# Reordering the pieces of a pipelined softmax step: older scaling and reciprocals ahead of the newest minimum and exponentials

## The edit

Within each step of the list, the pieces `probs` (item s-3) and `inverses` (item s-2) now stand ahead of `exps` (item s-1). The pieces themselves, the buffers and TensorE's own order are the same.

```diff
         if step < n and (here == "B" or step % 2 == 0):
             put("scores", *items[step])
+        if 0 <= step - 3 < n:
+            put("probs", *items[step - 3])
+        if 0 <= step - 2 < n:
+            put("inverses", *items[step - 2])
         if 0 <= step - 1 < n:
             put("exps", *items[step - 1])
-        if 0 <= step - 2 < n:
-            put("inverses", *items[step - 2])
-        if 0 <= step - 3 < n:
-            put("probs", *items[step - 3])
         if 0 <= step - 5 < n and items[step - 5][1] % 2 and items[step - 5][2] == 3:
             kd, h, _ = items[step - 5]
             put("pv", kd, h // 2)
```

## The program it belongs to

```python
def probs(q, k):                                   # kind B, per block of 128 queries
    s = jnp.einsum('bqhd,bkhd->bhqk', sl(q), k) * scale + bias
    return jax.nn.softmax(jnp.where(causal, s, -jnp.inf), axis=-1)
a = probs(q1, k1) - lam * probs(q2, k2)
return jnp.einsum('bhqk,bkhd->bqhd', a, v)
...
s = jnp.einsum('bqhd,bkhd->bhqk', qs, k) * scale   # kind C, per block
p = jax.nn.softmax(jnp.where(causal, s, -jnp.inf), axis=-1)
return jnp.einsum('bhqk,bkhd->bqhd', p, v)
```

## Baseline

| | before |
|---|---|
| median of 3 runs | 2933.22 us (2933.20 to 2933.54) |
| the profiled execution's own time | 2934.33 us |
| span in the profile | 2932.2 us |
| PE (TensorE matmul) busy | 2900.4 us, 99% |
| PEld (TensorE weight load) busy | 2474.8 us, 84% |
| DVE (VectorE) busy | 1953.8 us, 67% |
| ACT (ScalarE) busy | 1285.1 us, 44% |
| POOL (GpSimd) busy | 271.5 us, 9% |
| granted TensorE clock, mean | 0.999 |
| share of PE in the chain that ended last | 93% |

### Its profile

How to read it: one execution, slowest core, us unless ns; L and a number is a source line. 1 busy time by engine, 2 the same in 40 slices (tenths; PEclk the granted TensorE clock), 3 DMA queues, 4 the chain that set the end, 5 groups by cost and what they waited for, 6 DMA issues and landing times.

```text
span 2932.2 us, 39072 instructions
## 1 busy us (share of the span) xinstructions
PE 2900.4 (99%) x16334; PEld 2474.8 (84%) x16334; DVE 1953.8 (67%) x2860; ACT 1285.1 (44%) x1988; POOL 271.5 (9%) x222
## 2 busy tenths in 40 slices
PE   8999999999999999999999999999999999999998
PEld 6766899977667999979999998888888888889997
DVE  4576777864757677685646556667777793577675
ACT  4554354434635454463324244443343325354444
POOL 0232000030230000110000000100101021000000
PEclk9999999999999999999999999999999999999999
DMA  5114424441124323212121213121212133322232
GB/s 193 45 56 168 158 98 160 155 164 65 44 103 155 105 101 108 95 72 87 58 72 66 72 65 108 58 90 57 94 47 94 49 117 129 121 85 98 101 108 80
DMA packets 45200, 285.81 MB, mean 97 GB/s; under 512 B 5151, under 2 KB 5679, under 8 KB 19552
## 3 DMA queue, kind: packets, MB, share of 16 engines
q1 hardware_dynamic: 40464, 255.08, 24.9%
q0 software_dynamic: 4560, 28.23, 2.6%
HBM read 277.50 MB, written 5.79 MB: 97 GB/s over the span
## 4 chain that ended last, share of the span: by engine, by line
PE 93%; DVE 3%; ACT 2%; DMA 1%; issue 1%; POOL 0%; SPq 0%; DVEq 0%; POOLq 0%; ACTq 0%
PE ps L866 19%; PE ps L868 19%; PE ps L867 19%; PE ps L1121 10%; PE ps L1123 10%; PE ps L1122 10%; PE ps L1039 2%; PE ps L1052 1%; PE ps L1066 1%; PE ps L965 1%; DVE wlo L2050 1%; DMA MW<-wstream 1%; PE ps L892 0%; PE ps L888 0%; ACT whi L1383 0%
## 5 line engine op out<-in xcount | busy, mean ns | idle before, releaser
L2050 DVE TENSOR_TENSOR wlo<-wraw,whi 128x1536 fp32r<-128x1536 f32 (+2 forms) x220 | 421.8, 1917 | 216.0 <-ACT whi L1383 215.9
L1383 ACT ACTIVATE whi<-wraw 128x1536 fp32r<-128x1536 f32 (+2 forms) x220 | 351.4, 1597 | 459.2 <-PE ps L868 396.5
L866 PE MATMUL ps<-A1h,whi 128*128 128x512 f32 x1024 | 412.0, 402 | 8.8 <-DVE A1l L2081 8.7
L868 PE MATMUL ps<-A1h,wlo 128*128 128x512 f32 x1024 | 400.5, 391 | 0.0
L867 PE MATMUL ps<-A1l,whi 128*128 128x512 f32 x1024 | 400.3, 391 | 0.0
L1121 PE MATMUL ps<-A1h,whi 128*128 128x256 f32 (+1 forms) x836 | 245.5, 294 | 2.5 <-ACT ps L1680 1.5
L1123 PE MATMUL ps<-A1h,wlo 128*128 128x256 f32 (+1 forms) x836 | 244.8, 293 | 0.0
L1122 PE MATMUL ps<-A1l,whi 128*128 128x256 f32 (+1 forms) x836 | 244.7, 293 | 0.0
L866 PEld LDWEIGHTS ps<-A1h,whi 128*128 128x128 f32 x1024 | 193.6, 189 | 51.7 <-issue 12.0
L868 PEld LDWEIGHTS ps<-A1h,wlo 128*128 128x128 f32 x1024 | 192.8, 188 | 41.1
L867 PEld LDWEIGHTS ps<-A1l,whi 128*128 128x128 f32 x1024 | 193.3, 189 | 38.9 <-issue 2.2
(11 more groups left out here) (532 smaller groups left out, 7192.5 us busy)
## 6 DMA issues: line engine op xcount, KB each, us to landing
wraw<-wstream SPq DMA_DIRECT2D x159, 1024.0 KB, 4.9
wraw<-wstream SPq DMA_DIRECT2D x42, 768.0 KB, 4.4
wraw<-wstream SPq DMA_DIRECT2D x34, 640.0 KB, 3.8
MW<-wstream SPq DMA_DIRECT2D x20, 1024.0 KB, 7.6
MW<-wstream POOLq DMA_DIRECT2D x14, 1024.0 KB, 5.9
wraw<-wstream SPq DMA_DIRECT2D x4, 960.0 KB, 5.3
TB<-gd POOLq DMA_DIRECT2D x1, 2560.0 KB, 13.3
X<-xT SPq DMA_DIRECT2D x4, 512.0 KB, 7.6
```

Of the source, the lines that this page charges most:

```text
L866: mm(o, l[0], r[0], start=start, stop=False)
L868: return mm(o, l[1], r[0], start=False, stop=stop)
L1383: act(whi[i_ % 2][:, 0:n], wraw[i_ % 2][:, 0:n], ACT.Copy, bias=0.0, scale=1.0).then_inc(ev("hi", i_).by(act_whi), 1)
L2050: tt(wlo[i_ % 2][:, 0:n], wraw[i_ % 2][:, 0:n], raw(whi[i_ % 2][:, 0:n]), SUB).then_inc(ev("lo", i_).by(dve_wlo), 1)
```

## Forecast, written ahead of the run

The prediction took TensorE to bound the kernel where the change acts. About 1.5 us won from transposes, less about 0.5 us given back by later PSUM banks, gave 2932.2 us, range 2928.5 to 2938.0 us.

## On the chip

The kernel needs nearly the same time, 0.15% more.

| | before | after |
|---|---|---|
| median | 2933.47 us (2932.70 to 2935.05, 20 runs) | 2937.91 us (2936.57 to 2940.32, 20 runs) |
| ratio after to before | | 1.0015, 95% interval 1.0009 to 1.0021 |
| profiled execution's own time, span | 2934.33 us, 2932.2 us | 2938.31 us, 2936.2 us |
| PE busy | 2900.4 us, x16334 | 2903.1 us, x16334 |

The change makes the kernel 4.4 us slower, 0.15%, and the interval excludes no change.

The account below looks back on a forecast made before the run.

Parts of the forecast that it names:

- TensorE bounds this stretch; a perfect order could return about 3.4 us: From 125 to 220 and 745 to 860 us TensorE idles 1.63 and 1.79 us; perfect softmax order returns about 3.4 us.
- The probability is ready sooner and TensorE's transposes find it waiting, 1.5 us won: Scaling and reciprocal precede the minimum on VectorE; probability ready about 0.6 us sooner, about 1.5 us won from TensorE's transposes.
- PSUM banks return a little later, 0.5 us given back: Banks that hold TensorE's results come back a little later, giving back about 0.5 us.
- The minimum was to come up to 0.56 us later: On VectorE the minimum, and with it ScalarE's exponential, comes up to 0.56 us later.
- The ring of minimum, exponential and reciprocal, 1.8 us, fits into a mean step of 2.4 us: Reciprocal between an exponential and the next minimum closes a loop of about 1.8 us; fits about 2.4 us with little room.
- The strongest way to slower: Loop too long where 512 keys meet little filler work: 0.4 us per widest step, 24 steps, both layers; about 2942 us.
- That the time stays within 0.2%: Whole kernel: same time, chance 0.75; faster by over 0.2% (5.9 us) 0.10, slower 0.15.

## Review

### Why the prediction was wrong

The main cause of the slowdown: what the change puts ahead of the newest minimum makes that minimum and its exponential late. TensorE then waits for the PSUM bank that the exponential still reads (one of seven buffers in which TensorE's results stand until another engine has read them), or, in some of the other orders tried, for a probability that comes behind it. With the minimum and exponential put back first and the two other pieces still exchanged, the kernel took 2933.61 us against 2933.14 us before, while the whole change costs 4.4 us.

- *TensorE bounds this stretch; a perfect order could return about 3.4 us.* The bound held as a ceiling on the gain. It says nothing of how much a worse order can cost: the change cost 2.9 us within the attention of each layer.
- *The probability is ready sooner and TensorE's transposes find it waiting, 1.5 us won.* This gain did not come about. The wait named for the scaled probability, 1.4 us, is gone from the list, but the transposes' waits rose in total from 3.0 to 4.7 us, mostly because of the bank they take: the largest wait, 1.53 us in each layer against 0.69 us before, ends 0.05 us behind the exponential that read it. Only about 0.25 us was won, at one place in each layer.
- *PSUM banks return a little later, 0.5 us given back.* This is the step that failed: the term had the right sign and was far too small. The minimum was to come up to 0.56 us later; it began 0.7 to 0.9 us later behind its scores in kinds A and C (layer 1: from 2.93 to 3.83 us and from 2.95 to 3.63 us on average), the exponential ended 0.6 us later, and TensorE lost about 5.8 us in both layers together at the few matmuls that take the bank of a recent exponential (1.8 us of it came back elsewhere in the program). At one of these places, worth 0.84 us of the 2.9 us a layer, the kernel before had already waited 0.69 us for the same exponential, so there was no slack for a "little later".
- *The ring of minimum, exponential and reciprocal, 1.8 us, fits into a mean step of 2.4 us.* A mean over steps was the wrong measure. TensorE was held mostly where a new pair of heads begins (about 2.5 of the 2.9 us of a layer): its own work is then of 128 or 256 keys, while VectorE and ScalarE, one to three steps behind, still have the 384- and 512-key items of the pair before. At one such place the 512-key exponentials, which had started 1.33 us apart, started 1.66 us apart. VectorE's waits in front of reciprocals rose from 5.0 to 20.1 us.
- *The strongest way to slower: the ring is too long at the widest steps, 2942 us.* The direction came true and the places nearly, the mechanism only half. With the probabilities alone moved ahead, the reciprocals waited 2.8 us, less than before, and the kernel still took 2937.02 us against 2932.97 us. With the reciprocals alone moved ahead it took 2937.43 us. Either is enough, and the two don't add up. Removing the reciprocal's wait, but leaving both pieces ahead of the minimum, made it 2941.17 us.
- *That the time stays within 0.2%.* It did, at 0.15% slower, but this is clear of the noise (1.0009 to 1.0021), and the forecast was a gain of about 1 us. The measured 2937.91 us lies 0.1 us inside the upper end of the stated range; that is luck, as no term of the sum leads there.

Not settled: how the 4.4 us of the whole change divide between the moved work and the wait, since each alone costs about as much as both together. A first guess that only the 512-key steps matter was wrong: keeping the old order in those steps still left 3.5 us of loss, and changing only those cost 2.4 us. That the bank is the link is read from the traces (at the places of the loss TensorE starts 0.05 to 0.11 us behind the end of the exponential, as 804.88 after 804.83 us) and from the program's order of banks, which the change leaves as it was; a kernel with another assignment of banks was not tried.

### What to carry to other kernels

In a software pipeline on engines that run in program order, put first in each step the piece whose end frees the busiest engine's buffer, and behind it the older pieces that have a step of slack; moving the "ready" work ahead looks free and isn't. Judge the slack at the tightest step, where small work of the bound engine meets large work of the others, not by the mean step. Where the bound engine's order is unchanged, set its instructions of the two traces beside each other one by one: the differences show the few places of a loss that busy time and idle time mostly hide.

### What the runs showed of the hardware

The scaling of a 128x384 probability on VectorE took 0.39 to 0.44 us in most places and, in one or two places a layer of most kernels, 0.92 to 1.51 us beside GpSimd's subtraction of weights, with the same shape. In the kernel before this long one stood behind the minimum:

```profile
815.10 1.49 DVE L2152 TENSOR_SCALAR PP<-PP,small 128x384 f32<-128x384 f32 x1
```

There it delayed nothing that TensorE waited for; ahead of the minimum, with the reciprocal one step later, the scores behind it waited 1.38 us. The Trainium skill (SBUF — State Buffer, Who interferes with whom) says that such a scaling can share a port pair with GpSimd, that the pair is an exclusive lock, and that issue order decides who blocks. The traces agree in so far as the same scaling took 0.40 us in the changed kernel (at 818.42 us) within a stretch of the same GpSimd work, so that it is not simply slower beside GpSimd.

A scaling that reads the reciprocal issued just before it started 0.18 to 0.20 us behind it (the kernel with the reciprocal one step later, 96 places), against 0.08 us where the reciprocal ahead was another item's (the kernel before, 94 places).
